# Fewer own blocks in the first six steps, ordered first loads, and two more ring slots in a GLA/NSA transformer block

## Chip, cores and metric

One Trainium2 chip, 8 cores, one program. The time is the device time of the slowest core in microseconds. Four of the cores (1, 3, 5, 7) compute one quarter of the tokens' own work each; the other four (0, 2, 4, 6) run the same instructions with row indices out of bounds, so that their gathers move nothing, and end some 100 us earlier.

## The reference

One layer over 256 tokens with D = 2048: an input projection of width about 17 thousand, a gated-linear-attention mixer (GLA), a sparse attention mixer (NSA), a gated merge and a feed-forward part, all in float32.

```python
h = rms_norm(x, g_mix[l])
z = h @ w_in[l]
gq, gk, gv, gr, glr, nq, nkv, ngate, mgate = jnp.split(z, split_points, axis=-1)
o_gla = gla_mixer(gq, gk, gv, gr, glr, w_gla_gate[l], b_gla_gate[l], g_gla_out[l])
o_nsa = nsa_mixer(nq, nkv, ngate, ...)
gate_a, gate_b = jnp.split(jax.nn.sigmoid(mgate), 2, axis=-1)
merged = gate_a * (o_gla @ w_proj_gla[l]) + gate_b * (o_nsa @ w_proj_nsa[l])
x = x + merged @ w_out[l]
h = rms_norm(x, g_ffn[l])
x = x + (jax.nn.silu(h @ w_ffn_gate[l]) * (h @ w_ffn_up[l])) @ w_ffn_down[l]
return rms_norm(x, g_final)
```

## The kernel before, in words

Each working core owns 64 tokens and streams all weights once: 308 blocks of 128 x 2048 float32 (1,048,576 bytes), in the fixed order ORDER that stream_order() makes. TensorE uses the blocks in that order, and each use ends with an increment of block_done.

There are three kinds of blocks. A "kv" block is a part of a projection that every core needs for all 256 tokens (gk0, gk1, kc, vc, ks, kw, vs, vw; four blocks each, 32 in all). It is taken as a high and a low part: ScalarE rounds it to w_hi, VectorE subtracts to w_lo (split, L894 and L1173, half a block at a time), and TensorE makes 48 matmuls of it (L554; L546 for vs and vw, 24 rows of the profile). An "own" block belongs to a projection of the core's own 64 tokens and costs 4 matmul instructions (L525, which the profile counts as 8). A "cmp" block (L569, 8 of them) belongs to the compression network of NSA.

The program has 32 steps. Step s is the kv block s, the own blocks own_of_step(s), in steps 20 to 27 one cmp block, and what after_step names (sums, small projections, transposes). The 86 own blocks of the steps are spread evenly, 2 or 3 a step. Behind step 31 come the NSA heads (8 items, two own blocks beside each), and then own blocks alone to the end.

The blocks come in through a ring of 8 slots of 8 KB a partition. GpSimd issues each as an indirect DMA (gather, L407): the first eight as soon as their slot has been zeroed, block n after block n - 8 is done (block_done). After 130 such single blocks the rest comes in 89 pairs (L431, 16 KB a partition), in 7 double slots: four of them are the ring, three lie where h_hi, h_lo and w_hi/w_lo lay and are free when the last kv block (number 122) is done. So 14 blocks can be on the chip or on their way in the last part, and 8 before it.

SyncE issues the other loads at the start, one behind another with no wait (L369 to L382): row indices, par, x_T (x transposed, four parts of 512 KB, one for each of the first four kv blocks), h_own_T, x_in, constants, h_tok (two of 1 MB), ws, w_gate, more constants, and small ones. By their shapes they are 7.17 MB in all. GpSimd issues gather 1 only when xT_landed1 has come.

On ScalarE's in-order queue step s is: upper_parts(s) for s < 4 (h_hi out of x_T part s, L861), split(s), and what `if s == ...` names: squares() (L868, L873, which waits for x_in and both parts of h_tok) after split(1), roots_in() after split(2), gla_queries() after split(4) and so on. VectorE does the like (lower_parts, split, roots_in and the GLA decay chain, each at its step). On TensorE own_sum stands after step 1, root_row_and_low_rank (L594, L584) after step 2, decay_gates(0, 1) (L617) after step 3. The memory R_GK holds gk_T and then u_T, which the last own block of unit gv1 reads last; later it holds act_T and merged.

Of the kernel before, what the change touches and what calls it, by code (L numbers as in the profile page):

```python
# [30 lines left out]
P = 128  # L31
# [42 lines left out]
SLOTS, MORE = 8, 6  # L74
# [31 lines left out]
OWN_LEAD, OWN_STEPS = 0, 86  # L106
# [23 lines left out]
def own_of_step(s):  # L130

    first, end = (OWN_LEAD + (OWN_STEPS - OWN_LEAD) * i // STEPS for i in (s, s + 1))
    return range(first, end)


def stream_order():

    order = [("own", o) for o in range(OWN_LEAD)]
# [14 lines left out]
SINGLES = LAST_KV + SLOTS + (len(ORDER) - LAST_KV - SLOTS) % 2  # L153
PAIRS = (len(ORDER) - SINGLES) // 2
DOUBLE_SLOTS = (SLOTS + MORE) // 2


def place_pairs():

    freed = {SLOTS // 2 + i: LAST_KV + 1 for i in range(MORE // 2)}
    for n in range(SINGLES):
        freed[n % SLOTS // 2] = max(freed.get(n % SLOTS // 2, 0), n + 1)
# [18 lines left out]
def build(nc, wstream, wpairs, x_all, x_rows, own_rows, x_own, rows, consts, params, wsmall, w_gate, w2, out_gains, out):  # L183
    with ExitStack() as ctx:
# [17 lines left out]
        for n, w in CONSTS.items():  # L202
# [15 lines left out]
        double = [at(f"double{i}", (P, 2 * SB), r) for i, r in enumerate(  # L218
            [R_RING + 16 * K * d for d in range(SLOTS // 2)] + [R_H, R_H + 16 * K, R_W])]
        h_own_T = sb("h_own_T", P, KT, T)  # L220
# [34 lines left out]

        h_tok = at("h_tok", (P, NT, D), R_X)
# [30 lines left out]
        act_T = at("act_T", (P, KT_FF, T), R_GK)  # L287
        merged = at("merged", (P, U, COL), R_GK + 12 * K)
# [24 lines left out]
        S = {n: ctx.enter_context(nc.semaphore(n)) for n in names + [f"landed{s}" for s in range(SLOTS)] + [  # L313
# [53 lines left out]
        def _(sp):  # L367
# [24 lines left out]
        def _(pool):  # L392
# [6 lines left out]
            def gather(n):  # L399

                if n in POOL_ZEROES:
                    pool.wait_ge(S["pool_zeroed"], POOL_ZEROES.index(n) + 1)
                elif n in DVE_ZEROES:
                    pool.wait_ge(S["dve_zeroed"], DVE_ZEROES.index(n) + 1)
                else:
                    pool.wait_ge(S["block_done"], n - SLOTS + 1)
                nc.gpsimd.indirect_dma_start(  # L407
                    ring[n % SLOTS][:, :], None, stream_rows, bass.IndirectOffsetOnAxis(ap=row_index[:, 0:1], axis=0),
                    element_offset=n * P * SB, bounds_check=P - 1, oob_is_err=False).then_inc(S[f"landed{n % SLOTS}"], 16)
# [10 lines left out]
            nc.gpsimd.memset(attn[:, :, :], 0.0).then_inc(S["attn_zeroed"], 1)  # L420

# [15 lines left out]
        def _(pe):  # L437
            used = [0]

            def next_block():  # L440
# [284 lines left out]

            def own_sum():
# [13 lines left out]
            def rows_transposed(name, unit, u):  # L740
                def go():
# [85 lines left out]
        def _(act):  # L827
# [54 lines left out]
            def split(s):  # L882

                n = PLACE["kv", s]
                act.wait_ge(S[f"landed{n % SLOTS}"], 16 * (n // SLOTS + 1))
                for half in range(2):
# [6 lines left out]
                    part = ring[n % SLOTS][:, half * SB // 2:(half + 1) * SB // 2]  # L893
# [81 lines left out]
            for s in range(STEPS):  # L975
# [93 lines left out]
        def _(dve):  # L1069
# [60 lines left out]
            for s in DVE_ZEROES:  # L1130
# [466 lines left out]
```

## Time and profile before

| what | us |
|---|---|
| median of 3 runs | 874.13 (871.7 to 883.44) |
| the profiled execution, its own time | 870.11 |
| span of its slowest core (core 3) | 868.3 |
| spans of cores 1, 5, 7 | 867.2, 865.4, 866.7 |
| spans of cores 0, 2, 4, 6 | 769.2 to 770.0 |

The span runs from the first to the last instruction of a core; the execution's own time has 1.8 us more around it. "PE" is TensorE's matmuls, "ACT" ScalarE, "DVE" VectorE, "POOL" GpSimd. A row of a timeline gives start and duration, and in brackets how long the engine was idle before it and what ended that. PE's clock is given as a share of full speed.

### The profile page before, as it was taken

Reading aid. Unit: us, or ns where it says so; the run is one execution under the profiler, and the core shown is the slowest. Engines: PE = TensorE matmul, PEld = TensorE weight load, DVE = VectorE, ACT = ScalarE, POOL = GpSimd, SP = SyncE. Lnnn points to the kernel's source line nnn. Section 1 sums busy time; section 2 is a strip of 40 time slices with the busy share of each in tenths; the row PEclk is TensorE's granted clock in tenths of the full one; section 3 lists DMA queues with packets and bytes.
Section 4 is the critical chain, followed back from the end, with each engine's and each line's share of the span. In section 5 each row is a group of like instructions: output and inputs, shape, how many; then the busy total and the mean of one; then the engine's idle time right before and its main releaser. Section 6 shows DMA issues by size and latency. Waiting matters only on the chain.

```text
span 868.3 us, 9559 instructions; the slowest of 8 cores (769.2 to 868.3 us)
## 1 busy us (share of the span) xinstructions
PE 763.3 (88%) x4176; PEld 393.6 (45%) x4176; DVE 196.9 (23%) x299; ACT 141.9 (16%) x213; POOL 237.6 (27%) x232
## 2 busy tenths in 40 slices
PE   1899999999999999999999999877777777877775
PEld 1657767677776665556344333222222222422221
DVE  5233573322344132241333110100000000000001
ACT  3332424112021121131242000200000000000000
POOL 5331433422224444333311222121212112121200
PEclk9899999999999999999999999999999999999999
DMA  8997789988868999999999999999999999999994
GB/s 256 412 426 303 297 332 363 339 322 332 296 242 336 366 417 389 397 426 373 382 432 382 380 432 430 429 432 430 429 430 433 429 430 432 428 430 432 429 431 194
DMA packets 34180, 331.81 MB, mean 382 GB/s; under 512 B 4053, under 2 KB 4181, under 8 KB 5850
## 3 DMA queue, kind: packets, MB, share of 16 engines
q0 software_dynamic: 31536, 322.98, 90.8%
q1 hardware_dynamic: 2602, 8.22, 2.8%
q8 instruction: 33, 0.54, 0.2%
q14 instruction: 9, 0.07, 0.0%
HBM read 330.66 MB, written 0.52 MB: 381 GB/s over the span
## 4 chain that ended last, share of the span: by engine, by line
PE 58%; DMA 37%; issue 1%; POOL 1%; DVE 1%; ACT 1%; SPq 0%; DVEq 0%; POOLq 0%; ACTq 0%
DMA double<-wpairs,row_index 33%; PE bank L525 29%; PE bank L554 15%; PE bank L546 5%; DMA ring<-wstream,row_index 3%; PE bank L658 2%; PE bank L569 2%; PE bank L721 1%; DMA x_T<-x_rows 1%; PE bank L696 1%; POOL ring L394 1%; POOL ring L407 1%; PE bank L469 1%; PE bank L706 0%; PE bank L645 0%
## 5 line engine op out<-in xcount | busy, mean ns | idle before, releaser
L407 POOL DMA_INDIRECT ring<-wstream,row_index x130 | 140.7, 1082 | 256.6 <-PE bank L554 138.7
L525 PE MATMUL bank<-double,f_T 128*64 128x512 f32 (+1 forms) x768 | 162.2, 563 | 47.7 <-DMA double<-wpairs,row_index 47.7
L431 POOL DMA_INDIRECT double<-wpairs,row_index x89 | 88.1, 990 | 334.7 <-PE bank L525 319.5
L554 PE MATMUL bank<-h_hi,w_hi 128*128 128x256 f32 x384 | 114.1, 297 | 24.7 <-DVE w_lo L1173 24.7
L525 PE MATMUL bank<-ring,h_own_T 128*64 128x512 f32 x576 | 129.6, 597 | 0.0
L525 PEld LDWEIGHTS bank<-double,f_T 128*64 128x64 f32 x768 | 53.5, 136 | 152.1 <-issue 90.2
L1173 DVE TENSOR_TENSOR w_lo<-ring,w_hi 128x1024 fp32r<-128x1024 f32 x64 | 77.4, 1225 | 184.3 <-ACT w_hi L894 184.3
L554 PE MATMUL bank<-h_lo,w_hi 128*128 128x256 f32 x384 | 111.2, 290 | 0.0
L554 PE MATMUL bank<-h_hi,w_lo 128*128 128x256 f32 x384 | 110.9, 289 | 0.0
L894 ACT ACTIVATE w_hi<-ring 128x1024 fp32r<-128x1024 f32 x64 | 66.6, 1055 | 244.9 <-PE bank L554 129.4
L525 PE MATMUL bank<-double,act_T 128*64 128x512 f32 x352 | 80.6, 599 | 23.9 <-DMA double<-wpairs,row_index 23.7
L554 PEld LDWEIGHTS bank<-h_hi,w_hi 128*128 128x128 f32 x384 | 76.3, 199 | 32.9 <-issue 32.8
L554 PEld LDWEIGHTS bank<-h_lo,w_hi 128*128 128x128 f32 x384 | 76.3, 199 | 0.1
L554 PEld LDWEIGHTS bank<-h_hi,w_lo 128*128 128x128 f32 x384 | 76.3, 199 | 0.0
L525 PEld LDWEIGHTS bank<-ring,h_own_T 128*64 128x64 f32 x576 | 39.0, 137 | 71.4 <-issue 68.6
L525 PEld LDWEIGHTS bank<-double,act_T 128*64 128x64 f32 x352 | 23.4, 136 | 80.3 <-DMA double<-wpairs,row_index 41.0
L1056 ACT ACTIVATE ffn_gate<-bank,rs 128x512 f32<-128x512 f32 (+1 forms) x6 | 3.9, 652 | 180.1 <-PE bank L525 180.1
L525 PE MATMUL bank<-ring,u_T 128*64 128x512 f32 x128 | 28.8, 597 | 0.0
L525 PE MATMUL bank<-double,m_T 128*64 128x512 f32 x128 | 28.3, 594 | 0.0
L525 PE MATMUL bank<-double,on_T 128*64 128x512 f32 x128 | 27.9, 594 | 0.0
L525 PE MATMUL bank<-double,og_T 128*64 128x512 f32 x112 | 27.1, 605 | 0.0
L1460 DVE SCALAR_TENSOR_TENSOR ffn_gate<-bank,rs,ffn_gate 128x512 f32<-128x512 f32 (+1 forms) x6 | 4.2, 706 | 95.5 <-ACT ffn_gate L1056 95.5
(173 smaller groups left out, 517.0 us busy)
## 6 DMA issues: line engine op xcount, KB each, us to landing
ring<-wstream,row_index POOLq DMA_INDIRECT x130
x_T<-x_rows SPq DMA_DIRECT2D x4, 512.0 KB, 9.2
h_tok<-x_all SPq DMA_DIRECT2D x2, 1024.0 KB, 29.1
double<-wpairs,row_index POOLq DMA_INDIRECT x89, 29.5
h_own_T<-own_rows SPq DMA_DIRECT2D x1, 512.0 KB, 16.6
x_in<-x_own SPq DMA_DIRECT2D x1, 512.0 KB
ws<-wsmall SPq DMA_DIRECT2D x1, 512.0 KB, 35.2
w_gate_sb<-w_gate SPq DMA_DIRECT2D x1, 512.0 KB
```

The source lines that it names most:

```text
L394: nc.gpsimd.memset(ring[s][:, :], 0.0).then_inc(S["pool_zeroed"], 1)
L407: nc.gpsimd.indirect_dma_start(ring[n % SLOTS][:, :], None, stream_rows, bass.IndirectOffsetOnAxis(ap=row_index[:, 0:1], axis=0), element_ ...
L431: nc.gpsimd.indirect_dma_start(double[d][:, :], None, pair_rows, bass.IndirectOffsetOnAxis(ap=row_index[:, 0:1], axis=0), element_offset=m ...
L469: end = nc.tensor.transpose(bank[:, i * P:(i + 1) * P], st[:, i * P:(i + 1) * P], ident[:, :])
L525: end = nc.tensor.matmul(acc_of(name)[j * T:(j + 1) * T, 0:width], stationary(name, k, j), w[:, i * width:(i + 1) * width], start=k == 0 a ...
L546: end = nc.tensor.matmul(pair[t][:, :], h[:, k, rows], w[half][:, cols], start=k == 0 and m == 0, stop=k == KT - 1 and m == 2)
L554: end = nc.tensor.matmul(o, w[half][:, cols], h[:, k, :], start=k == 0 and f % 2 == 0 and m == 0, stop=k == KT - 1 and f % 2 == 1 and m == 2)
L569: end = nc.tensor.matmul(bank[n * HALF:n * HALF + NC4, 0:CMP_HIDDEN], flat[n][:, l, :, :].rearrange("p h j -> p (h j)"), w[:, (4 * n + i) ...
L658: end = nc.tensor.matmul(bank[:, i * SEQ:(i + 1) * SEQ], h_tok[:, t, k * P:(k + 1) * P], attn[:, t, :], start=t == 0, stop=t == NT - 1)
L696: nc.tensor.matmul(pair[0][:, :], q, ksw_T[:, :, g, :], start=True, stop=True)
L894: nc.scalar.activation(w_hi[half][:, :], part, ACT.Copy).then_inc(S["hi_ready"], 1)
L1173: nc.vector.tensor_tensor(w_lo[half][:, :], part, f32(w_hi[half][:, :]), ALU.subtract).then_inc(S["lo_ready"], 1)
```

## The change

- own_of_step: one own block in each of the steps 0 to 5 (RAMP = 6), and the other 80 spread over steps 6 to 31, three a step (four in steps 18 and 31). It was 2 or 3 in every step. The sum of 86 stays, and so does every block's work.
- Small work that depends on those blocks stands one or two steps later (own_sum after step 2, root row and low rank after step 3, ..., squares() after split(2), roots_in() at step 3, the GLA chain one step later each, og0 after step 26, og1 and the hidden transposition after step 29).
- SyncE waits for x_T part 0 before it issues part 1; h_own_T comes behind part 1; part 2 and all that follows wait until the first gathered block (kv 0) has landed.
- Two slots more (EARLY = 2) in R_GK, free for gathers once gv1's last block is done (block 106). place_blocks() works out for each single block its slot and the number of done blocks that frees it. The pairs get 8 double slots (16 blocks) for 7 (14).
- act_T moves from R_GK to R_GLA_R (12 KB with the gates a and b behind it), merged to h_own_T's memory.
- The zeroes of attn are written by VectorE, second in its queue, and no longer by GpSimd behind the gathers. TensorE multiplies them five times (WARM = 5) ahead of its first block.

```diff
-SLOTS, MORE = 8, 6
+SLOTS, EARLY, MORE = 8, 2, 6
...
-OWN_LEAD, OWN_STEPS = 0, 86
+RAMP, OWN_STEPS = 6, 86
+WARM = 5
...
 def own_of_step(s):
-    first, end = (OWN_LEAD + (OWN_STEPS - OWN_LEAD) * i // STEPS for i in (s, s + 1))
+    first, end = (min(i, RAMP) + (OWN_STEPS - RAMP) * max(i - RAMP, 0) // (STEPS - RAMP) for i in (s, s + 1))
     return range(first, end)
...
-SINGLES = LAST_KV + SLOTS + (len(ORDER) - LAST_KV - SLOTS) % 2
+SINGLES = LAST_KV + SLOTS + EARLY
+SINGLES -= (len(ORDER) - SINGLES) % 2
-DOUBLE_SLOTS = (SLOTS + MORE) // 2
+DOUBLE_SLOTS = (SLOTS + EARLY + MORE) // 2
+def place_blocks():
+    free, held = deque((s, 0) for s in range(SLOTS)), [0] * (SLOTS + EARLY)
+    places, done = [], 0
+    for n in range(SINGLES):
+        while not free:
+            free.append((places[done][0], done + 1))
+            if done == LAST_BLOCK["gv1"]:
+                free.extend((SLOTS + i, done + 1) for i in range(EARLY))
+            done += 1
+        slot, after = free.popleft()
+        places.append((slot, held[slot], after))
+        held[slot] += 1
+    return places
...
-        double = [at(f"double{i}", (P, 2 * SB), r) for i, r in enumerate(
-            [R_RING + 16 * K * d for d in range(SLOTS // 2)] + [R_H, R_H + 16 * K, R_W])]
+        double = [at(f"double{i}", (P, 2 * SB), r) for i, r in enumerate(
+            [R_RING + 16 * K * d for d in range(SLOTS // 2)] + [R_GK, R_H, R_H + 16 * K, R_W])]
+        ring += [at(f"ring{SLOTS + i}", (P, SB), R_GK + 8 * K * i) for i in range(EARLY)]
...
-        act_T = at("act_T", (P, KT_FF, T), R_GK)
-        merged = at("merged", (P, U, COL), R_GK + 12 * K)
+        act_T = at("act_T", (P, KT_FF, T), R_GLA_R)
+        merged = at("merged", (P, U, COL), R_OWN)
...
             for c in range(4):
+                if c == 1:
+                    sp.wait_ge(S["xT_landed0"], 16)
+                if c == 2:
+                    sp.dma_start(h_own_T[:, :, :], own_rows).then_inc(S["own_T_landed"], 16)
+                    sp.wait_ge(S[f"landed{PLACES[PLACE['kv', 0]][0]}"], 16)
                 sp.dma_start(x_T[:, 4 * c:4 * c + 4, :], x_rows[c]).then_inc(S[f"xT_landed{c}"], 16)
-            sp.dma_start(h_own_T[:, :, :], own_rows).then_inc(S["own_T_landed"], 16)
...
-                    pool.wait_ge(S["block_done"], n - SLOTS + 1)
+                    pool.wait_ge(S["block_done"], PLACES[n][2])
...
-            nc.gpsimd.memset(attn[:, :, :], 0.0).then_inc(S["attn_zeroed"], 1)
...
+            pe.wait_ge(S["attn_zeroed"], 1)
+            for _ in range(WARM):
+                nc.tensor.matmul(tp[1][:, :], attn[:, 0, 0:P], attn[:, :, :].rearrange("p t q -> p (t q)"), start=True,
+                                 stop=True)
...
-            after_step = {1: own_sum, 2: root_row_and_low_rank, 3: decay_gates(0, 1), 4: decays_and_branches,
-                          5: gq_transposed, 6: head_gains, 12: gla_scores,
+            after_step = {2: own_sum, 3: root_row_and_low_rank, 4: decay_gates(0, 1), 5: decays_and_branches,
+                          7: gq_transposed, 8: head_gains, 12: gla_scores,
...
-                if s == 1:
+                if s == 2:
                     squares()
-                if s == 2:
+                if s == 3:
                     roots_in()
...
-            for s in DVE_ZEROES:
+            zero(DVE_ZEROES[0])
+            nc.vector.memset(attn[:, :, :], 0.0).then_inc(S["attn_zeroed"], 1)
+            for s in DVE_ZEROES[1:]:
                 zero(s)
```

SyncE's queue at the start, before the change (the semaphores that a row waits for stand in brackets):

```order
L370 DMA par<-params 128x104
L372 DMA x_T<-x_rows 128x1024 x4
L373 DMA h_own_T<-own_rows 128x1024
L374 DMA x_in<-x_own 128x1024
L375 DMA const_first<-consts 128x256
L377 DMA h_tok<-x_all 128x2048 x2
```

and after it:

```order
L402 DMA x_T<-x_rows 128x1024
L402 DMA x_T<-x_rows 128x1024 [waits xT_landed0]
L400 DMA h_own_T<-own_rows 128x1024
L402 DMA x_T<-x_rows 128x1024 [waits landed0]
L402 DMA x_T<-x_rows 128x1024
L403 DMA x_in<-x_own 128x1024
L404 DMA const_first<-consts 128x256
L406 DMA h_tok<-x_all 128x2048 x2
```

The four parts of x_T are now in two groups with a wait ahead of each of parts 1 and 2, and x_in and h_tok stand behind the wait for block 0.

TensorE at the end of step 1 before the change (ring_57 to ring_59 are slots 4 to 6, L476 is own_sum, the L554 rows around are kv blocks 1 and 2):

```order
L554 MATMUL bank<-h_hi,w_lo_66 128x256
L525 MATMUL bank<-ring_57,h_own_T 64x512 x4
L525 MATMUL bank<-ring_58,h_own_T 64x512 x4
L525 MATMUL bank<-ring_59,h_own_T 64x512 x4
L476 MATMUL bank<-sumsq,const_first 128x1
L554 MATMUL bank<-h_hi,w_hi_63 128x256
L554 MATMUL bank<-h_lo,w_hi_63 128x256
```

and after it (ring_56 is slot 3; L582 is the kv block's line now, L553 the own block's):

```order
L582 MATMUL bank<-h_hi,w_hi_64 128x256
L582 MATMUL bank<-h_lo,w_hi_64 128x256
L582 MATMUL bank<-h_hi,w_lo_66 128x256
L553 MATMUL bank<-ring_56,h_own_T 64x512 x4
L582 MATMUL bank<-h_hi,w_hi_63 128x256
L582 MATMUL bank<-h_lo,w_hi_63 128x256
```

Step 1 has one own block for three, so kv block 2 is the stream's block 4 and no longer block 7, and own_sum has gone behind step 2.

GpSimd at the change from single blocks to pairs, before (the number behind ring and double is the slot):

```order
L407 DMA ring7_60<-wstream,row_index_52 128x2048 [waits block_done]
L407 DMA ring0_53<-wstream,row_index_52 128x2048 [waits block_done]
L407 DMA ring1_54<-wstream,row_index_52 128x2048 [waits block_done]
L431 DMA double6_73<-wpairs,row_index_52 128x4096 [waits block_done]
L431 DMA double5_72<-wpairs,row_index_52 128x4096 [waits block_done]
L431 DMA double4_71<-wpairs,row_index_52 128x4096 [waits block_done]
```

and after:

```order
L436 DMA ring2_55<-wstream,row_index_52 128x2048 [waits block_done]
L436 DMA ring8_108<-wstream,row_index_52 128x2048 [waits block_done]
L436 DMA ring9_109<-wstream,row_index_52 128x2048 [waits block_done]
L436 DMA ring3_56<-wstream,row_index_52 128x2048 [waits block_done]
L436 DMA ring4_57<-wstream,row_index_52 128x2048 [waits block_done]
L436 DMA ring5_58<-wstream,row_index_52 128x2048 [waits block_done]
L458 DMA double7_107<-wpairs,row_index_52 128x4096 [waits block_done]
L458 DMA double6_106<-wpairs,row_index_52 128x4096 [waits block_done]
```

Slots 8 and 9 come into the turn with blocks 115 and 116, both freed by block 106. The last kv block is number 121 (it was 122). Block 129, the last single one, waits for block 119 to be done (it waited for block 121), and four double slots at once are free when the last kv block is done (it was three).

## Rows read from the trace of the kernel before

**Rows 1.** Page, section 4: shares of the chain of waits.
```profile
PE 58%; DMA 37%; issue 1%; POOL 1%; DVE 1%; ACT 1%; SPq 0%; DVEq 0%; POOLq 0%; ACTq 0%
```
**Rows 2.** Stretches: length, busy us by engine, PE's clock, DMA share, GB/s.
```profile
0.00:10.00 10.00, 0.00 (x0) 0.00 (x0) 7.63 (x6) 3.19 (x6) 3.14 (x6) 1.00 0.66 158
10.00:20.00 10.00, 1.27 (x6) 1.30 (x7) 3.25 (x5) 3.60 (x6) 7.61 (x6) 1.00 1.01 342
20.00:30.00 10.00, 10.00 (x60) 7.30 (x59) 2.81 (x5) 0.00 (x0) 7.98 (x11) 1.00 1.00 383
30.00:40.00 10.00, 6.05 (x31) 6.05 (x30) 2.36 (x2) 7.00 (x9) 1.09 (x2) 0.66 1.01 421
40.00:50.00 10.00, 8.12 (x47) 4.23 (x46) 2.94 (x6) 3.98 (x8) 3.95 (x4) 1.00 1.01 421
330.00:360.00 30.00, 30.00 (x162) 16.58 (x158) 8.10 (x10) 7.02 (x9) 14.74 (x13) 1.00 0.99 384
390.00:420.00 30.00, 30.00 (x145) 15.94 (x141) 4.65 (x5) 5.27 (x7) 12.01 (x13) 1.00 0.93 355
470.00:490.00 20.00, 20.00 (x102) 8.14 (x102) 3.91 (x11) 3.02 (x10) 3.36 (x4) 1.00 0.92 333
592.00:740.00 148.00, 112.42 (x512) 35.78 (x508) 8.40 (x12) 2.75 (x4) 29.66 (x30) 1.00 1.01 430
```
**Rows 3.** Waits from 0 to 62 us: waiter, releaser, total, times, longest.
```profile
PE bank L554 <- DVE w_lo L1173: 24.7, 3, 18.7
```
**Rows 4.** ScalarE's timeline from 14 to 40 us and at 353 us.
```profile
16.27 2.00 ACT L894 ACTIVATE w_hi<-ring 128x1024 fp32r<-128x1024 f32 x2 [7.45 <-DMA ring<-wstream,row_index]
18.18 1.69 ACT L861 ACTIVATE h_hi<-x_T,par 128x256 fp32r<-128x256 f32 x4
33.43 1.04 ACT L868 ACTIVATE own_junk<-x_in 128x1024 f32<-128x1024 f32 x1
38.05 1.91 ACT L873 ACTIVATE square_junk<-h_tok 128x2048 f32<-128x2048 f32 x1 [1.39 <-DMA h_tok<-x_all]
...
353.63 2.00 ACT L894 ACTIVATE w_hi<-ring 128x1024 fp32r<-128x1024 f32 x2 [10.60 <-DMA ring<-wstream,row_index]
```
**Rows 5.** The chain of waits in order of time: start, length, what.
```profile
47.65 1.06 ACT w_hi L894
...
50.11 7.44 PE bank L554 x48
57.54 5.30 PE bank L525 x24
...
67.15 5.94 PE bank L554 x48
...
76.67 1.92 PE bank L617 x8
78.59 5.75 PE bank L554 x48
...
360.33 5.71 PE bank L546 x24
366.04 5.30 PE bank L525 x24
371.34 1.73 PE bank L569 x16
...
828.46 29.49 DMA double<-wpairs,row_index
857.99 3.68 PE bank L525 x16
```
**Rows 6.** DMA queues from 20 to 46 us: packets, MB, share of 16 engines.
```profile
q0 software_dynamic: 923, 6.68, 62.6%
q1 hardware_dynamic: 925, 3.86, 37.7%
```

More of the change, by code:

```diff
@@ L14 @@
 import itertools
+from collections import deque
 from contextlib import ExitStack
@@ L130, in own_of_step @@
 def own_of_step(s):
-    first, end = (OWN_LEAD + (OWN_STEPS - OWN_LEAD) * i // STEPS for i in (s, s + 1))
+    first, end = (min(i, RAMP) + (OWN_STEPS - RAMP) * max(i - RAMP, 0) // (STEPS - RAMP) for i in (s, s + 1))
     return range(first, end)
 def stream_order():
-    order = [("own", o) for o in range(OWN_LEAD)]
+    order = []
     for s in range(STEPS):
@@ L217, in build @@
                       for m, n in enumerate(("w_hi", "w_lo")))
[L218 to L220 removed]
+        R_OWN = region(4 * K)
+        h_own_T = at("h_own_T", (P, KT, T), R_OWN)
         w2_sb = sb("w2_sb", P, 2, 2, HD)
@@ L312, in build @@
             merged_ready sumsq_ffn sigmoid_ready sumsq_out y_ready""".split()
-        S = {n: ctx.enter_context(nc.semaphore(n)) for n in names + [f"landed{s}" for s in range(SLOTS)] + [
+        S = {n: ctx.enter_context(nc.semaphore(n)) for n in names + [f"landed{s}" for s in range(SLOTS + EARLY)] + [
             f"pair_landed{d}" for d in range(DOUBLE_SLOTS)]}
@@ L444, in next_block @@
                 if n < SINGLES:
-                    pe.wait_ge(S[f"landed{n % SLOTS}"], 16 * (n // SLOTS + 1))
-                    return ring[n % SLOTS][:, :]
+                    slot, held, _ = PLACES[n]
+                    pe.wait_ge(S[f"landed{slot}"], 16 * (held + 1))
+                    return ring[slot][:, :]
                 d, held, _ = PAIR_PLACES[(n - SINGLES) // 2]
@@ L882, in split @@
             def split(s):
-                n = PLACE["kv", s]
-                act.wait_ge(S[f"landed{n % SLOTS}"], 16 * (n // SLOTS + 1))
+                slot, held, _ = PLACES[PLACE["kv", s]]
+                act.wait_ge(S[f"landed{slot}"], 16 * (held + 1))
                 for half in range(2):
@@ L892, in split @@
                             act.wait_ge(S["kv_half_done"], s)
-                    part = ring[n % SLOTS][:, half * SB // 2:(half + 1) * SB // 2]
+                    part = ring[slot][:, half * SB // 2:(half + 1) * SB // 2]
                     nc.scalar.activation(w_hi[half][:, :], part, ACT.Copy).then_inc(S["hi_ready"], 1)
@@ L1167, in split @@
             def split(s):
-                n = PLACE["kv", s]
+                slot = PLACES[PLACE["kv", s]][0]
                 for half in range(2):
                     dve.wait_ge(S["hi_ready"], 2 * s + half + 1)
-                    part = ring[n % SLOTS][:, half * SB // 2:(half + 1) * SB // 2]
+                    part = ring[slot][:, half * SB // 2:(half + 1) * SB // 2]
                     nc.vector.tensor_tensor(w_lo[half][:, :], part, f32(w_hi[half][:, :]), ALU.subtract).then_inc(
```

51 lines of the change are left out of this document (27 added, 24 removed).

## The prediction

> **What bounds the kernel now.** I read the chain of waits first, by share and then in order of time, then stretches of the span with their GB/s, then the queue of ScalarE at the start. The chain is 58% TensorE and 37% DMA [rows 1], and in order of time these are two parts: from 50 us to about 525 us nearly every piece is a TensorE group, behind that long DMA pieces with 3.7 us of TensorE between them. In the second part the DMA moves 430 GB/s without a pause [rows 2]. A block is 1,048,576 bytes, so it costs 2.44 us there, while TensorE needs 1.77 us for it (5.30 us for three, [rows 5]). In the first part TensorE is the bound: a step of one kv and three own blocks is 5.94 + 5.30 = 11.2 us for four blocks that the DMA could bring in 9.8 us.
>
> So the end is set thus: the DMA runs without a pause from the last moment at which the ring is full, and what is then still to come costs 2.44 us a block. Two things move the end: the moment at which TensorE has worked off the kv steps and the NSA items, and how many blocks the DMA is ahead by then.
>
> Before 50 us there is a third part. TensorE waits 24.7 us in three waits for w_lo, 18.7 us of them ahead of its first block [rows 3], and behind w_lo and w_hi the one that came last is the DMA [rows 4]. The DMA is busy all that time after its first 10 us [rows 2]. The last of the three waits ends at 50.11 us with kv block 2, whose weights were there at 47.65 us [rows 5]. Landing to first matmul is 2.46 us. From there TensorE isn't kept waiting for data until the far end of the kv steps.
>
> **The early steps.** What counts is which stream block the last awaited kv block is. Before, kv block 2 is block 7, so 8 blocks had to land: 8.39 MB and, beside them, nearly all of the 7.17 MB of other loads (the rows add up to 13.0 MB at 40 us and 16.3 MB at 47.65 us, [rows 2]). After, kv blocks 1, 2, 3 are blocks 2, 4, 6. I work out when kv block 3 can start; from then on each step takes TensorE longer than its blocks take the DMA.
>
> Block 0: with SyncE's later loads held back, ahead of it or beside it stand between 0.57 MB (x_T part 0, par) and 1.62 MB (also part 1 and h_own_T). With its own 1.05 MB that is 1.62 to 2.67 MB, which the stretches of before had moved at 10.1 and at 13.2 us. I take 11.7 us; it was there at 16.27 us [rows 4]. Blocks 1 to 6 (6.29 MB) follow at the gathers' rate beside other loads, 6.68 MB in 26 us = 257 GB/s [rows 6]: 36.2 us, so kv block 3 could start at 38.7 us. If on the contrary all other loads have landed too by then, 14.5 MB are needed, which were moved at 43.5 us: start at 46.0 us. ScalarE stands between the two: squares() now lies ahead of x_T part 3 and split(3), and it waits for h_tok. Behind the wait for block 0 there are 3.8 MB to the end of h_tok, at 3.86 MB in 26 us = 148 GB/s [rows 6] until 37.3 us (the second part came at 38.05 us before, [rows 4]). Then 2.1 us of square, 1.7 us of upper_parts, and 2.46 us: 43.6 us. TensorE itself is there at 39.6 us (from 14.1 us three kv blocks of 6.7 us, three own blocks of 1.77 us). I take 44.8 us, between 43.6 and 46.0.
>
> A kv block started after a wait costs 7.44 us with the clock at half for its first part, 5.94 us without [rows 5]; 6.7 us is the middle. So kv block 4 can start at 44.8 + 6.7 + 1.77 + 4.31 (root row and low rank: from 57.54 + 5.30 to 67.15) = 57.6 us. Before, it started at 78.59 us, but with ten own blocks and a decay_gates behind it where there are now four and none. The six still to come are 10.6 us and decay_gates 1.92 us: 70.1 us against 78.59, a gain of **8.5 us** on TensorE. Ends: 6.5 us if kv block 3 starts at 46.0 us with a cold clock (7.44), and 14.4 us if nothing but TensorE (39.6 us) and a warm clock rule it.
>
> On the two queues' shares a rule of the Trainium skill says something else. It states that each DMA engine takes turns between the queues that have work, packet by packet (page "DMA: Bandwidth & Descriptors", section "Queues, rings and completion order"). The row has 62.6% of the time for the gathers and 37.7% for SyncE's loads [rows 6], so turns are taken but they aren't equal in time. By equal turns blocks 1 to 6 would land at about 42.7 us and kv block 3 would start at 45.2 us, 0.4 us behind my value; the sum stays as it is.
>
> **The five matmuls of zeroes.** They are 10 passes of a shape that costs 0.22 us each at full clock (5.30 us for 24), 2.2 to 4.4 us, and run from about 4 us on in a time in which TensorE has nothing to do. They end at about 8 us, some 6 us ahead of kv block 0. After a wait from 30 to 34 us the clock in the stretch 30 to 40 us is granted at 0.66 [rows 2], so the gap will make the warm-up worthless. Value 0; if it works, 1.5 us on kv block 0, which later waits swallow. If it delayed block 0 it would be by no more than its 4.4 us, ahead of waits that take as much. The zeroes of attn cost VectorE 0.5 us behind its first ring slot and free GpSimd of as much: nothing.
>
> **Two slots more.** They let the DMA be 16 blocks ahead for 14 when the ring is last full. That needs DMA time which it now stands idle: 390 to 420 us has 355 of 430 GB/s, 5.2 us missing, and 470 to 490 us 333, 4.5 us missing [rows 2]. Both come from full slots. Two blocks cost 4.9 us of these 9.7 us, so they can be brought. From then on there are two blocks less to come: **4.9 us**. Bounds: 0 if the DMA has no time to bring them, 4.9 us at most, as nothing else of the second part changes.
>
> **The rest.** Own blocks moved from steps 0 to 5 into steps 6 to 31 cost TensorE the same there, 1.77 us each. The GLA chain on VectorE and ScalarE goes one step (11 us) later and is needed a step or more later too, but for gla_scores, which stays after step 12 with gla_keys at step 12: a multiply at the step's start, hidden by three own blocks (5.3 us). If it weren't, 1 to 2 us. Step 28 has more on ScalarE (gates of hidden, values of vs, squares of gv1); one step's slack of 10 us hides it, without that 1 to 3 us. The moved buffers cost nothing.
>
> **The sum.** 870.1 - 8.5 - 4.9 = 856.7 us as an execution like the profiled one (span 868.3 us and 1.8 around it). The median of the runs shown is 4.0 us above that execution, so 860.7 us against 874.13: 1.5% faster. A measurement of this kernel tells about 2% (17.5 us) from no change, so this is within.
>
> **Rivals.**
> - The DMA falls behind in steps 20 to 27. Now all of these have five blocks (three own, kv, cmp; they had 14 in three steps) in 5.71 + 5.30 + 1.73 = 12.7 us [rows 5]. At the 384 GB/s of 330 to 360 us five blocks cost 13.7 us: 0.9 us a step, 7.3 us in eight. The spare is small: weights at 353.63 us could start TensorE at 356.1 us, it started at 360.33 us, 4.2 us [rows 4, 5]. That costs 3.1 us of waits and the time to fill the new slots: gain 5.4 us, 868.7 us. Against it: with demand higher the same DMA gave 421 to 430 GB/s elsewhere [rows 2]. Chance 0.17.
> - The early gain is larger: kv block 3 as soon as TensorE is free (39.6 us), because ScalarE finds h_tok there. Gain 14.4 + 4.9 = 19.3 us: 855 us. For it: the gathers alone would allow 38.7 us. Against it: h_tok is issued some 5 us later than before. Chance 0.15.
> - The slots do nothing: freed by block 106, filled only when the DMA has time. Gain 8.5 us, 865.6 us. Chance 0.08.
> - Slower: the ordered loads starve the others. squares() stands ahead of split(3) in ScalarE's queue, kv block 3 and all of TensorE hang on it. From h_tok's landing to kv block 3 it is 6.3 us. The two gains are gone when kv block 3 starts 13.4 us later, at 58.2 us, so h_tok would land at 51.9 us, for 37.3 us in my sum; 3.8 MB from 11.7 us on would have to come at 95 GB/s, not 148. At 60 GB/s it would land at 75.0 us, 37.7 us behind my sum: 898 us. Chance 0.04.
>
> My sum has 0.56. The range is 851 to 872 us: from the larger early gain (855 us) with 4 us for the spread of the medians, to the first rival (868.7 us) with the same; what is outside is part of the second and the last rival. Faster by over 2% is below 856.6 us: the second rival and the edge of mine, 0.16. Slower by over 2%: 0.03. Within: 0.81.
>
> **What the profile after would show.** Weights of kv block 0 at ScalarE by 10 to 13 us; kv block 3 starting at 43 to 46 us, kv block 4 near 58 us, and no wait for w_lo longer than 1 us behind that. The last kv block ends about 8 us earlier than now. 390 to 420 us above 400 GB/s for 355. The last block landing at about 844.5 us for 857.99 [rows 5], with the 10.3 us behind it unchanged. Wrong would be: waits for w_lo in steps 20 to 31, a kv block 3 behind 50 us, or a last landing that moves less than the end of the kv steps.

## The result and the profile after

The changed kernel takes 866.99 us (median of 18 runs) against 874.69 us of the kernel before; the ratio is 0.9934, with a 95% interval of 0.9911 to 0.9958. Applied to the 874.13 us of the runs shown, the ratio is 5.8 us less (the medians, over several chips, are 7.7 us apart). The forecast had 13.4 us less. Both kernels have executions in which a core or a die runs at a lower granted clock and ends later; the ratios here leave these out, and the times of single events come from traces whose core 3 was not disturbed. Spans of the working cores are 862.0, 862.7, 863.1 and 864.6 us (cores 1, 3, 5, 7), against 867.2, 868.3, 865.4 and 866.7.

The stretches of the changed kernel, core 7 (the slowest), with the columns of [rows 2]:

```profile
0.00:10.00 10.00, 6.39 (x10) 2.74 (x10) 7.57 (x6) 3.19 (x6) 3.14 (x6) 1.00 0.70 169
10.00:20.00 10.00, 6.58 (x40) 6.14 (x39) 6.60 (x11) 3.71 (x6) 4.93 (x4) 0.83 0.95 267
20.00:30.00 10.00, 3.66 (x18) 2.04 (x18) 0.00 (x0) 0.00 (x0) 8.51 (x11) 0.77 0.99 325
30.00:40.00 10.00, 5.13 (x21) 3.77 (x18) 4.04 (x6) 3.60 (x6) 1.99 (x2) 0.50 1.01 424
...
330.00:360.00 30.00, 30.00 (x161) 17.20 (x158) 7.68 (x12) 6.18 (x8) 13.93 (x13) 1.00 1.00 414
390.00:420.00 30.00, 30.00 (x148) 16.43 (x146) 5.59 (x6) 6.67 (x8) 11.63 (x12) 1.00 1.01 420
470.00:490.00 20.00, 19.66 (x98) 8.44 (x100) 3.95 (x11) 3.29 (x11) 3.21 (x4) 1.00 0.99 411
```

The three last rows are as forecast: the DMA no longer stands at 390 to 420 us (420 GB/s for 355), and 330 to 360 us is faster, not slower. The first rows are not: by 40 us the DMA has moved 11.9 MB (12.1 MB on core 3) where it had moved 13.0 MB before [rows 2], and TensorE has worked 3.66 us of the ten from 20 to 30 us, where it worked all ten before.

ScalarE's timeline in the same kernel and core, for [rows 4]:

```profile
11.43 2.00 ACT L930 ACTIVATE w_hi<-ring 128x1024 fp32r<-128x1024 f32 x2 [2.56 <-DMA ring<-wstream,row_index]
13.86 1.71 ACT L897 ACTIVATE h_hi<-x_T,par 128x256 fp32r<-128x256 f32 x4 [0.42 <-DMA x_T<-x_rows]
33.80 2.00 ACT L930 ACTIVATE w_hi<-ring 128x1024 fp32r<-128x1024 f32 x2 [18.24 <-DMA ring<-wstream,row_index]
...
44.99 1.06 ACT L930 ACTIVATE w_hi<-ring 128x1024 fp32r<-128x1024 f32 x1 [2.10 <-PE bank L582]
45.95 1.04 ACT L904 ACTIVATE own_junk<-x_in 128x1024 f32<-128x1024 f32 x1
```

The weights of kv block 0 are there at 11.43 us (16.27 before), but those of kv block 1 only at 33.80 us, although they are the third block of the stream and no longer the fourth. GpSimd's and SyncE's timelines say why:

```profile
4.02 1.13 POOL L436 DMA_INDIRECT ring<-wstream,row_index  x1 [1.47 <-DVE ring L1164]
14.63 1.12 POOL L436 DMA_INDIRECT ring<-wstream,row_index  x1 [9.48 <-DMA x_T<-x_rows]
15.75 1.82 POOL L423 MEMSET ring<- 128x2048 f32 x1
17.73 1.09 POOL L436 DMA_INDIRECT ring<-wstream,row_index  x1 [0.16 <-POOL ring L423]
```
```profile
1.66 5.83 SPq L402 DMA_DIRECT2D x_T<-x_rows  x2
7.53 0.43 SPq L400 DMA_DIRECT2D h_own_T<-own_rows  x1
11.43 0.80 SPq L402 DMA_DIRECT2D x_T<-x_rows  x2
12.27 0.62 SPq L403 DMA_DIRECT2D x_in<-x_own  x1
...
13.62 1.22 SPq L406 DMA_DIRECT2D h_tok<-x_all  x2
```

Gather 1 waits for x_T part 1. That part is now issued only when part 0 has landed, at about 7 us, and has landed itself by 13.86 us, when ScalarE starts on it. The gather follows at 14.63 us. In the three microseconds before it SyncE has issued x_T parts 2 and 3, x_in and the constants, with h_tok on its way, so all of that lies ahead of or beside gathers 1 and 2.

The chain of waits in order of time, from 33 us:

```profile
33.80 1.06 ACT w_hi L930
34.89 1.24 DVE w_lo L1211
36.26 8.70 PE bank L582 x48
...
55.86 5.99 PE bank L582 x48
61.84 1.87 PE bank L553 x8
63.71 0.64 PE bank L622 x4
64.35 3.66 PE bank L612 x64
68.01 5.94 PE bank L582 x48
...
407.27 5.67 PE bank L574 x24
...
854.30 3.68 PE bank L553 x16
```

Kv block 1 starts at 36.26 us, kv block 3 at 55.86 us and kv block 4 at 68.01 us. The forecast had 44.8 and 57.6 us for the last two. Kv block 4 has 12.5 us of work less ahead of it than before (six own blocks and decay_gates), so the fair comparison adds them: 80.5 us on core 7 against 77.94 before, and 78.7 us on core 3 (66.20 + 12.5) against 78.59 [rows 5]. The early part has lost 2.6 us on one core and 0.1 us on the other; it has not gained 8.5. The last block lands at 854.30 us for 857.99 [rows 5]. The last kv block starts on core 3 at 405.49 us, for 407.30 before; it has one own block (1.77 us) less ahead of it, so TensorE has come out of the kv steps within 0.1 us of where it did before.

### The profile page after: what moved, and what is told of

It reads as the page before. It is cut to its first block, busy times and chain, and to the rows that moved or that the text cites. A ratio compares the mean times of both kernels' runs of the same rounds, so it can differ in the third digit from the quotient of the medians.

```text
span 864.6 us, 9578 instructions; the slowest of 8 cores (774.8 to 864.6 us)
## 1 busy us (share of the span) xinstructions
PE 769.5 (89%) x4186; PEld 395.3 (46%) x4186; DVE 197.1 (23%) x300; ACT 142.7 (17%) x214; POOL 237.6 (27%) x231
## 4 chain that ended last, share of the span: by engine, by line
PE 61%; DMA 34%; ACT 2%; DVE 1%; issue 1%; POOL 0%; SPq 0%; DVEq 0%; POOLq 0%; ACTq 0%
DMA double<-wpairs,row_index 31%; PE bank L553 31%; PE bank L582 15%; PE bank L574 5%; DMA ring<-wstream,row_index 2%; PE bank L686 2%; PE bank L597 2%; DMA x_T<-x_rows 1%; PE bank L749 1%; PE bank L497 1%; PE bank L724 1%; PE bank L734 0%; PE bank L673 0%; PE bank L612 0%; PE bank L746 0%
## 5 line engine op out<-in xcount | busy, mean ns | idle before, releaser
L553 PE MATMUL bank<-double,f_T 128*64 128x512 f32 (+1 forms) x768 | 161.6, 562 | 42.3 <-DMA double<-wpairs,row_index 42.3
L553 PE MATMUL bank<-ring,h_own_T 128*64 128x512 f32 x576 | 131.7, 603 | 6.3 <-DMA ring<-wstream,row_index 6.3
L582 PE MATMUL bank<-h_hi,w_hi 128*128 128x256 f32 x384 | 113.4, 295 | 9.2 <-DVE w_lo L1211 9.2
L553 PEld LDWEIGHTS bank<-double,f_T 128*64 128x64 f32 x768 | 53.4, 136 | 145.9 <-issue 87.7
L582 PE MATMUL bank<-h_lo,w_hi 128*128 128x256 f32 x384 | 110.5, 288 | 0.0
L582 PE MATMUL bank<-h_hi,w_lo 128*128 128x256 f32 x384 | 110.3, 287 | 0.0
L553 PE MATMUL bank<-double,act_T 128*64 128x512 f32 x352 | 80.6, 599 | 25.0 <-DMA double<-wpairs,row_index 24.9
L582 PEld LDWEIGHTS bank<-h_hi,w_hi 128*128 128x128 f32 x384 | 75.5, 197 | 19.1 <-issue 18.9
L582 PEld LDWEIGHTS bank<-h_lo,w_hi 128*128 128x128 f32 x384 | 75.6, 197 | 0.1
L582 PEld LDWEIGHTS bank<-h_hi,w_lo 128*128 128x128 f32 x384 | 75.5, 197 | 0.0
L553 PEld LDWEIGHTS bank<-ring,h_own_T 128*64 128x64 f32 x576 | 39.2, 138 | 77.7 <-issue 74.8
L553 PEld LDWEIGHTS bank<-double,act_T 128*64 128x64 f32 x352 | 23.4, 136 | 81.4 <-DMA double<-wpairs,row_index 42.1
L553 PE MATMUL bank<-ring,u_T 128*64 128x512 f32 x128 | 28.7, 596 | 0.0
L553 PE MATMUL bank<-double,m_T 128*64 128x512 f32 x128 | 28.1, 594 | 0.0
L553 PE MATMUL bank<-double,on_T 128*64 128x512 f32 x128 | 27.9, 594 | 0.0
L553 PE MATMUL bank<-double,og_T 128*64 128x512 f32 x112 | 27.1, 605 | 0.0
L574 PE MATMUL bank<-w_hi,h_hi 128*128 128x512 f32 x64 | 25.8, 404 | 0.0
```

The costliest lines, as they stand in the source:

```text
L553: end = nc.tensor.matmul(acc_of(name)[j * T:(j + 1) * T, 0:width], stationary(name, k, j), w[:, i * width:(i + 1) * width], start=k == 0 a ...
L574: end = nc.tensor.matmul(pair[t][:, :], h[:, k, rows], w[half][:, cols], start=k == 0 and m == 0, stop=k == KT - 1 and m == 2)
L582: end = nc.tensor.matmul(o, w[half][:, cols], h[:, k, :], start=k == 0 and f % 2 == 0 and m == 0, stop=k == KT - 1 and f % 2 == 1 and m == 2)
```

## The experiments

Eleven kernels. "Kv 3" is the start of kv block 3's matmuls, "last kv" that of kv block 31, "last landing" the start of the final own blocks' group, all on core 3, us.

| run | edit | ratio (95% interval) | kv 3 | last kv | last landing |
|---|---|---|---|---|---|
| before | | 1 | 67.15 | 407.30 | 857.99 |
| after | | 0.9934 (0.9911 to 0.9958) | 54.05 | 405.49 | 852.36 |
| e1 | slots only | 0.9921 (0.9883 to 0.9960) | 66.43 | 406.60 | 852.24 |
| e2 | after, loads unordered | 0.9828 (0.9776 to 0.9880) | 47.20 | 398.63 | 846.57 |
| e3 | after, gather 1 freed | 0.9959 (0.9913 to 1.0005) | 52.75 | 406.15 | 854.05 |
| e4 | fewer early own blocks only | 0.9897 (0.9852 to 0.9941) | 46.02 | 397.48 | 849.14 |
| e5 | e3, squares() a step later | 0.9842 (0.9794 to 0.9890) | 42.18 | 394.43 | 841.40 |
| e6 | e2, squares() a step later | 0.9833 (0.9779 to 0.9887) | 45.52 | 397.17 | 843.89 |
| e7 | e2, gather 1 freed | 0.9861 (0.9814 to 0.9909) | 46.04 | 397.47 | 846.41 |
| e8 | e2, no warm-up | 0.9838 (0.9797 to 0.9879) | 45.84 | 397.25 | 843.79 |
| e9 | ordered loads only | 1.0009 (0.9968 to 1.0049) | 68.86 | 409.01 | 860.05 |
| e10 | after, squares() a step later | 0.9930 (0.9892 to 0.9967) | 53.17 | 404.79 | 851.33 |
| e11 | e2, RAMP = 4 | 0.9868 (0.9818 to 0.9918) | 48.47 | 401.49 | 847.67 |

(Before, e1 and e9 have eight own blocks ahead of kv 3, the others three. In before, e1, e9 and e11 83 own blocks stand ahead of the last kv block, in the others 82.)

One trace decides less than its digits suggest. E11 has e2's program up to kv block 3 and starts it 1.3 us later, and within e2 kv 3 is at 46.8 to 49.0 us on the four working cores. Differences of about 1.5 us or less between two rows of the table decide nothing by themselves.

**e1, the slots alone.** Set out from the changed kernel: steps and SyncE's loads as before, no warm-up; the two slots (EARLY = 2), place_blocks(), the moved buffers and attn's zeroing on VectorE stay.

```diff
-RAMP, OWN_STEPS = 6, 86
+RAMP, OWN_STEPS = 0, 86
...
-                if c == 1:
-                    sp.wait_ge(S["xT_landed0"], 16)
...
-            for _ in range(WARM):
```

> Only the two slots and the moved buffers (steps, first loads and small work as before, no warm-up; the zeroes of attn stay with VectorE). Theory S (the slots give all of the measured gain, two blocks of 2.44 us): ratio 0.994, 4.9 us, with 390 to 420 us and 470 to 490 us above 400 GB/s and kv block 2 at 50 us as before. Theory S0 (the slots are filled too late and give nothing; the gain measured came from the early steps): ratio 1.000.

Measured 0.9921. The last kv block comes 0.7 us earlier than before, the last block 5.75 us, so 5.0 us are the slots'. The stretches of e1, core 3:

```profile
390.00:420.00 30.00, 30.00 (x144) 16.05 (x139) 3.95 (x5) 5.27 (x7) 11.86 (x12) 1.00 1.00 414
470.00:490.00 20.00, 20.00 (x102) 8.16 (x100) 3.21 (x10) 3.02 (x10) 3.95 (x4) 1.00 0.91 349
```

The blocks are brought where the DMA stood before (414 GB/s for 355); at 470 to 490 us the DMA stands as before (349 GB/s for 333, share 0.91), so the expectation for that stretch was wrong. Theory S stands, S0 falls.

**e2, the loads as before.** The changed kernel with SyncE's waits taken out.

```diff
             for c in range(4):
-                if c == 1:
-                    sp.wait_ge(S["xT_landed0"], 16)
-                if c == 2:
-                    sp.dma_start(h_own_T[:, :, :], own_rows).then_inc(S["own_T_landed"], 16)
-                    sp.wait_ge(S[f"landed{PLACES[PLACE['kv', 0]][0]}"], 16)
                 sp.dma_start(x_T[:, 4 * c:4 * c + 4, :], x_rows[c]).then_inc(S[f"xT_landed{c}"], 16)
+            sp.dma_start(h_own_T[:, :, :], own_rows).then_inc(S["own_T_landed"], 16)
```

> The changed kernel with SyncE's loads issued as before, without waits; steps, slots and warm-up stay. Theory O (the ordered loads took the early gain, since gather 1 waits for x_T part 1, which now is issued after part 0 has landed, and SyncE's other loads then go in a burst ahead of gathers 1 and 2): gather 1 at 11.6 us for 14.6, kv block 1 starting near 28 us for 36, kv block 3 at 45 to 49 us for 55.9, ratio about 0.986 to 0.988. Theory Q (ScalarE's squares ahead of split(3) took it): kv block 3 at 53 us or later, ratio within 0.002 of the changed kernel's 0.993.

Measured 0.9828, by the ratios 15 us less than before and 9 us less than the changed kernel. In the traces of core 3 the last landing is 11.4 us earlier than before and 5.8 us earlier than in the changed kernel. E2's chain on core 3:

```profile
15.62 19.74 DMA ring<-wstream,row_index
...
35.38 2.00 ACT w_hi L926 x2
37.38 1.05 ACT own_junk L900 x2
...
47.20 5.99 PE bank L578 x48
53.19 1.87 PE bank L549 x8
55.06 0.64 PE bank L618 x4
55.70 3.66 PE bank L608 x64
59.36 5.94 PE bank L578 x48
```

Weights of kv block 1 at 25.5 us (33.80 in the changed kernel), of kv block 2 at 35.38, kv block 3 at 47.20 us. Gather 1 went out at 8.87 us, earlier than the 11.6 us expected. Theory O stands, and Q's 53 us falls. The ratio came out better than the 0.986 expected. The time of 859.81 us lies 0.9 us from what had been forecast for the whole change; that is chance, for the forecast reached it with ordered loads and e2 has none.

**e3, the ordered loads with gather 1 freed.**

```diff
-                if n == 1:
-                    pool.wait_ge(S["xT_landed1"], 16)
                 gather(n)
```

> The changed kernel without the wait for x_T part 1 ahead of gather 1 (it only sets the pace, the slot's own zeroing is still waited for). Ordered loads stay. Theory O, first half (the late gather 1 is what costs): gather 1 near 5 us, kv block 0 a little later (13 us for 11.4), kv block 1 near 25 us, kv block 3 at 44 to 48 us, ratio 0.986. Theory O, second half (the burst of SyncE's loads alone costs): kv block 1 not before 31 us, ratio 0.991 or more. Theory Q: kv block 3 at 53 us, ratio 0.993.

Measured 0.9959: nothing gained on the changed kernel. The weights of kv blocks 1 and 2 are there at 21.96 and 31.56 us, as theory O's first half wants; its second half (the burst of loads alone holds kv block 1 back to 31 us) falls. Then comes kv block 3. E3's chain and ScalarE's timeline, core 3:

```profile
13.71 32.44 DMA h_tok<-x_all
...
48.16 1.60 ACT h_hi L895 x4
...
52.75 7.95 PE bank L580 x48
```
```profile
41.23 1.91 ACT L907 ACTIVATE square_junk<-h_tok 128x2048 f32<-128x2048 f32 x1 [6.62 <-DMA h_tok<-x_all]
46.16 1.91 ACT L907 ACTIVATE square_junk<-h_tok 128x2048 f32<-128x2048 f32 x1 [2.93 <-DMA h_tok<-x_all]
```

H_tok, issued at 13.7 us behind the wait for block 0, lands at 46.1 us, and ScalarE's queue, with x_T part 3 and split(3) behind squares(), waits for it. TensorE works 2.2 us of the ten from 40 to 50 us and starts kv block 3 at half clock (granted 0.50 from 52.8 to 55 us), so kv block 4, at 66.87 us, is no earlier than in the changed kernel (66.20). Theory Q had this number (53 us) and this place in ScalarE's queue, but it meant the changed kernel, where e2 and e10 show the late gather 1 as the first brake. It is also the mechanism of the forecast's rival on the slower side, at a smaller size.

**e4, fewer early own blocks alone.** The changed kernel with loads as before, no added slots and no warm-up.

```diff
-SLOTS, EARLY, MORE = 8, 2, 6
+SLOTS, EARLY, MORE = 8, 0, 6
...
-                if c == 1:
-                    sp.wait_ge(S["xT_landed0"], 16)
...
-            for _ in range(WARM):
```

> Only the own blocks of the first six steps and the small work moved with them; first loads as before, no added slots, no warm-up. If the early term of the forecast holds once the loads are not ordered: kv block 3 at 45 to 49 us, the last kv block 6 to 8 us earlier, ratio 0.991 to 0.993. If the ramp itself gives nothing (the own blocks moved behind are as dear as the waits they replace): ratio 1.000, kv block 4 at 66 us or later.

Measured 0.9897, a little more than expected, with kv block 3 at 46.02 and kv block 4 at 58.17 us, where the forecast had 44.8 and 57.6:

```profile
46.02 5.98 PE bank L578 x48
...
58.17 5.94 PE bank L578 x48
```

On before's scale kv block 4 is at 70.7 us, 7.9 us ahead of 78.59. E4 and e1 together would be 0.9818; e2, which has both, measured 0.9828. The two gains add.

**e5 and e10, squares() one step later.** ScalarE does squares() behind split(3), and what depends on it comes one step later; e5 also frees gather 1, e10 doesn't.

```diff
-                if s == 2:
+                if s == 3:
                     squares()
-                if s == 3:
+                if s == 4:
                     roots_in()
...
-            after_step = {2: own_sum, 3: root_row_and_low_rank, 4: decay_gates(0, 1), 5: decays_and_branches,
+            after_step = {3: own_sum, 4: root_row_and_low_rank, 5: decay_gates(0, 1), 6: decays_and_branches,
```

> The ordered loads with gather 1 freed (as e3) and ScalarE's squares() one step later, behind split(3), with the small work that depends on it one step later too; work is the same. e3 had kv block 1's and 2's weights early (22.0 and 31.6 us) and then lost it at kv block 3 (52.75 us), where ScalarE waited for h_tok until 46 us. If those two brakes (late gather 1, squares behind a late h_tok) are all that ordering costs: kv block 3 at 42 to 45 us, kv block 4 at 55 to 57 us, ratio 0.982 to 0.985. If ordering also costs DMA time in the first 30 us for good: kv block 3 at 48 us or later, ratio 0.988 or more.

> The changed kernel with squares() one step later, and gather 1 still waiting for x_T part 1 (e5 without the freed gather). Splits the two brakes. In the changed kernel kv block 3 started about 1 us after TensorE was free, so squares() alone cost 1 to 1.5 us there and the late gather 1 the rest: kv block 3 at 53 to 54.5 us, ratio 0.991 to 0.993. If squares() were the larger brake: kv block 3 at 48 us, ratio 0.986.

E5 measured 0.9842. Its weights are there at 10.50, 21.12, 31.93 and 39.68 us for kv blocks 0 to 3, and the last kv block starts at 394.43 us, 4.2 us ahead of e2's (3.6 us as the mean of the four working cores). ScalarE and TensorE at kv block 3, core 3:

```profile
39.68 2.01 ACT L928 ACTIVATE w_hi<-ring 128x1024 fp32r<-128x1024 f32 x2 [4.15 <-DMA ring<-wstream,row_index]
```
```profile
42.18 0.39 PE L580 MATMUL bank<-h_hi,w_hi 128*128 128x256 f32 x1
```

So ordering the loads does bring the first blocks earlier (e7, with gather 1 free and the loads unordered, has kv block 1's weights at 25.76 us), if nothing that TensorE needs stands behind what it delays. In the time it is not told from e2 (the intervals lie over each other; the medians are 858.78 and 859.81 us).

E10 measured 0.9930, with kv block 3 at 53.17 us (54.05 in the changed kernel) and the last kv block 0.7 us earlier, as expected of the late gather 1 as the first brake. Freeing the gather alone (e3) gained nothing and moving squares() alone gained 0.7 us (1.5 us as the mean of the four cores); both together (e5) brought the last kv block 11.1 us earlier than in the changed kernel. The two brakes lie one behind the other, and each hides the other.

**e6, e7, e8, e11: variations of e2.** E6 is e2 with the edit of e10:

```diff
-                if s == 2:
+                if s == 3:
                     squares()
```

> Loads as before (e2) with squares() one step later. In e2 TensorE stood idle about 1.2 us ahead of kv block 3, which started at 47.2 us behind squares. If ScalarE's queue is what kept it: kv block 3 at 45.5 to 46.2 us, 1 to 1.5 us gained on e2, ratio 0.981 for 0.983 (at the edge of what is measured; the trace decides). If it is the landing of block 6: kv block 3 at 47 us.

Kv block 3 at 45.52 us, 1.7 us ahead of e2's, and the last kv block 1.5 us ahead. The ratio, 0.9833, can't tell it, and the traces tell it only in part. ScalarE at split(3), core 3, in e2, e6 and e8:

```profile
44.12 1.99 ACT L926 ACTIVATE w_hi<-ring 128x1024 fp32r<-128x1024 f32 x2
```
```profile
43.05 2.00 ACT L926 ACTIVATE w_hi<-ring 128x1024 fp32r<-128x1024 f32 x2 [4.76 <-DMA ring<-wstream,row_index]
```
```profile
43.15 2.00 ACT L922 ACTIVATE w_hi<-ring 128x1024 fp32r<-128x1024 f32 x2 [0.32 <-DMA ring<-wstream,row_index]
```

In e2 split(3) follows squares() without a wait, so the queue held it. In e6 it waits 4.76 us for block 6's landing. But e8 has squares() where e2 has it and waits for that landing too, with kv block 3 at 45.84 us. Queue and landing are within about 1 us of each other, and which comes last differs from execution to execution; a gain by moving squares() in e2 is not shown.

E7 frees gather 1:

```diff
-                if n == 1:
-                    pool.wait_ge(S["xT_landed1"], 16)
```

> Loads as before (e2) and gather 1 without its wait for x_T part 1. Theory G (the earlier a gather is in its queue the better, since the two queues share by packets): kv block 1 at 22 to 24 us for 27, kv block 3 the same 47 us (it hangs on h_tok and squares), ratio 0.983. Rival: x_T part 1 and h_tok land later and kv block 3 is 2 us or more later, ratio 0.986.

Weights of kv block 1 at 25.76 us, 0.2 us later than in e2, not earlier, although its gather went out at 8.39 us for 13.10; kv block 3 at 46.04 us. Theory G's first half falls. Kv block 2's weights did come earlier, at 33.55 us for 35.38 (on the other working cores by 1.6 to 2.3 us), so an earlier gather behind SyncE's loads is not always without effect. The rival, a later kv block 3, falls as well. The ratio 0.9861 is not told from e2's.

E8 leaves the warm-up matmuls out:

```diff
-            pe.wait_ge(S["attn_zeroed"], 1)
-            for _ in range(WARM):
-                nc.tensor.matmul(tp[1][:, :], attn[:, 0, 0:P], attn[:, :, :].rearrange("p t q -> p (t q)"), start=True,
-                                 stop=True)
```

> Loads as before (e2) without the five matmuls of zeroes. Forecast's value is 0: kv block 3 and the time as in e2, ratio 0.983. If the warm-up keeps the clock up for kv block 0: that block 1.5 us longer without it, swallowed by the wait ahead of kv block 1, so no change in the time either way.

Weights of kv blocks 1 and 2 at 25.3 and 34.0 us (25.5 and 35.4 in e2), kv block 3 at 45.84 and the last kv block at 397.25 us, 1.4 us ahead of e2's, which is no more than traces differ by. The median is 860.12 us for 859.81, so the five matmuls of zeroes are worth nothing there.

E11 has one own block in each of the first four steps only:

```diff
-RAMP, OWN_STEPS = 6, 86
+RAMP, OWN_STEPS = 4, 86
```

> Loads as before (e2) with one own block in the first four steps only (RAMP = 4), three in steps 4 and 5. Theory: only what stands ahead of kv block 3 counts, since TensorE waits for no data behind it; kv block 3 at 47 us as in e2, the last kv block the same within 1 us, ratio 0.983. Rival (steps 4 and 5 still need the relief): waits for w_lo at kv blocks 5 and 6, ratio 0.986 or more.

Kv block 3 at 48.47 us, 1.3 us behind e2's, though nothing ahead of it was changed. The last kv block has one own block more ahead of it; less that it is 1.1 us later, and 0.1 us as the mean of the four cores. Median 859.79 us. The ratio doesn't decide, the trace is for the theory: no wait longer than the 3.1 us ahead of kv block 3.

**e9, ordered loads alone.** The kernel before with SyncE's new order.

```diff
+                if c == 1:
+                    sp.wait_ge(S["xT_landed0"], 16)
+                if c == 2:
+                    sp.dma_start(h_own_T[:, :, :], own_rows).then_inc(S["own_T_landed"], 16)
+                    sp.wait_ge(S["landed0"], 16)
                 sp.dma_start(x_T[:, 4 * c:4 * c + 4, :], x_rows[c]).then_inc(S[f"xT_landed{c}"], 16)
-            sp.dma_start(h_own_T[:, :, :], own_rows).then_inc(S["own_T_landed"], 16)
```

> The kernel before with nothing changed but SyncE's ordered loads (the wait for x_T part 0, h_own_T behind part 1, the wait for block 0; gather 1 still waits for x_T part 1). Theory O (ordering is a loss by itself): gather 1 at 14 to 15 us for 11.6, kv block 1 (stream block 3) at 37 to 39 us for 34, kv block 2 at 52 to 54 us for 50.1, 2 to 4 us slower, ratio 1.003 to 1.005. Rival (ordering costs only together with fewer own blocks, where kv block 1 is stream block 2 and squares() stands ahead of split(3)): kv block 2 at 50 to 51 us, ratio 1.000.

Measured 1.0009, which decides nothing. The trace is with theory O: gather 1 at 15.66 us for 11.60, weights of kv block 1 at 37.34 us for 31.52, kv block 2 at 53.27 us for 50.11, the last kv block 1.7 us later and the last landing 2.1 us later.

## Why the prediction was wrong

1. **Where the end is set.** Right: TensorE bounds the kv steps and the DMA the rest. Over e1, e2 and e4 the last landing followed the last kv block and the number of slots.
2. **Two slots, 4.9 us.** Right: 5.0 us in e1; e2 against e4, 2.6 us of last landing with 1.2 us of later kv steps, so 3.7 us (4.9 and 4.8 us as means of cores 1, 3 and 7).
3. **Fewer early own blocks, 8.5 us.** In the changed kernel it gave nothing (0.1 us lost on core 3). For this edit alone the size was right: 7.9 us in e4, 6.7 us in e2 (kv block 4 at 59.36 us). That is in part luck. The six blocks behind block 0 were forecast to land in 24.5 us; they took 29.2 us in e5, with both brakes off, and 26.4 us in e6, with the loads unordered, and block 0 itself came at 15.7 us in e4, not at 11.7. The value of 44.8 us came from the bounds (h_tok and all loads landed), not from that rate.
4. **The ordered loads.** This is the step that failed: "Blocks 1 to 6 (6.29 MB) follow at the gathers' rate beside other loads", counted from block 0's landing at 11.7 us. By it block 2 lands at 19.9 us; it landed at 33.80 (32.0 to 33.8 us on the four working cores). Left out was that gather 1 waits for x_T part 1, and that SyncE's new wait makes this part land near 14 us, so nothing of the stream is on its way from 11.4 to 14.6 us. The loads held back come in a burst just then: in the first 20 us on core 3 the gathers moved 1.16 MB and the other loads 3.49 MB, in e2 2.21 and 3.11 MB. From 10 to 30 us the DMA moved 6.2 MB on core 3 for 7.3 [rows 2]. "TensorE itself is there at 39.6 us" fell with it: kv block 1 began at 36.3 us and took 8.70 us, not 6.7, with the clock granted at 0.50 from 30 to 40 us, and TensorE was there at 54.6 us.
5. **The end of h_tok at 37.3 us.** Right in the changed kernel: it landed at 33.8 to 37.0 us on the four working cores (36.0 on core 7), and nothing waited for it, since split(2) was late itself. With gather 1 freed (e3) it landed at 46.1 us on core 3, 3.8 MB at about 110 GB/s for 148; there the gathers moved 3.10 MB in the first 20 us for 1.16. Early blocks and an h_tok near 37 us did not come together in any run with ordered loads: in the changed kernel h_tok came in time and the blocks late, in e3 and e5 the blocks came early and h_tok at 45 to 46 us (core 3).
6. **The five matmuls, 0.** Right in the sum where e8 tests it, next to e2. The way there was not: they took 6.9 us for 2.2 to 4.4, ended at 10.5 us for 8, and kv block 0 did begin at full clock on three of the four working cores. Behind it TensorE waited for kv block 1, which swallowed what that saved, as the prediction had it.
7. **The rivals.** The DMA did not fall behind in steps 20 to 27: 414 GB/s from 330 to 360 us, and no wait of TensorE for w_lo there. The slower rival's mechanism is real: e3 and e5 differ only in the place of squares() and of what depends on it, and kv block 3 starts at 52.75 us in the one and at 42.18 us in the other.

So the change is 9 us worse, by the ratios, than two of its three parts: e2, with the loads left as they were, takes 859.81 us (0.9828), and e5, with both brakes taken off the ordered loads, 858.78 us (0.9842). Both beat the changed kernel. Which of the two is faster is open. The burst alone is not the cost: e3 and e5 have it with gather 1 free, and kv block 1's weights are there at 21.96 and 21.12 us. Whether a late gather 1 would cost as much without the burst is open (the DMA moved 288 GB/s for 342 from 10 to 20 us on core 3); no run held the gather back without it.

The rule of the Trainium skill (page "DMA: Bandwidth & Descriptors", section "Queues, rings and completion order") is that each DMA engine takes turns, packet by packet, between the queues that have work. The packets of [rows 6] agree with it: 923 against 925. A gather's packets carried 7.2 KB each and the others' 4.2 KB, so equal turns are what the 257 GB/s already holds, and the 42.7 us that the prediction worked out for equal turns is the value for equal bytes. In the changed kernel the gathers' queue had no work for 3 us, and in the first 20 us on core 3 its packets took 17.8% of the engines' time and the others' 67.3%, in e2 33.7% and 55.1%.

## What to carry to other kernels

A wait put into one queue must be followed through every semaphore that another queue waits for: here SyncE's wait for part 0 moved part 1, and part 1 paced GpSimd's stream. When a load is held back, list what stands behind its consumer in that engine's in-order queue; two brakes in a row hide each other, so an experiment that takes off only one can show nothing. Where a ring bounds a stream that is later DMA-bound, each added slot is worth its transfer time, if the DMA stands somewhere before (here two slots gave 5.0 us, with 2.44 us a block).

## What was not expected of the hardware

TensorE's clock survived a pause. In the changed kernel on core 7 the warm-up ended at 10.5 us and kv block 0 began 3.42 us later at 0.28 us a matmul, with the clock granted at 1.00 (the upper level, 2.4 GHz) from 13.9 to 15.0 us. From 15.2 us on a matmul took 0.41 us, with 0.50 granted until 18.3 us, and then 0.28 us again. On cores 3 and 5 the pauses were 2.09 and 2.63 us and kv block 0 began at the upper level too; on core 1 the pause was 4.72 us and it began at the lower (1.2 GHz, 0.55 us for the first matmul). E9 has no warm-up, and its kv block 0, at about the same time (13.3 to 14.3 us), began at the lower level on all four cores. So it was the matmuls of zeroes that had raised the clock. In e2 the pause was 8.44 us and kv block 0 began at the lower level:

```profile
13.89 0.36 PE L582 MATMUL bank<-h_hi,w_hi 128*128 128x256 f32 x1 [3.42 <-DVE w_lo L1211]
14.21 0.28 PE L582 MATMUL bank<-h_hi,w_lo 128*128 128x256 f32 x1
...
15.40 0.41 PE L582 MATMUL bank<-h_hi,w_lo 128*128 128x256 f32 x1
```
```profile
18.32 0.55 PE L578 MATMUL bank<-h_hi,w_hi 128*128 128x256 f32 x1 [8.44 <-DVE w_lo L1207]
18.67 0.42 PE L578 MATMUL bank<-h_lo,w_hi 128*128 128x256 f32 x1
```

And x_T part 1, 512 KB issued alone in SyncE's queue ahead of h_own_T and beside one gather, took 6.8 us to land on core 3. As the second of four such parts issued together it took 8.7 us in the kernel before and 5.9 us in e2, so issuing it alone did not make it land clearly sooner.
